# Order of the first loads and of the first vector work in a decoder layer on eight cores: v weights, column set-up, bound sigmoid

## The diff under test

GpSimd issues weight parts 0 and 1 at the start, parts 2 and 3 after the bias of tile 1, and the first z part after the bias of tile 6; before it issued all five at the start. VectorE computes the statistics of tiles 0 and 1 before it waits for the transposed parameters, and the columns that follow from the sigmoid come after all tiles. ScalarE normalises tiles 0 and 1 before it copies the transposed convolution state, and takes the bound's sigmoid after the last v copy. TensorE waits for the two set-up results after the first tile's transposes.

```diff
@@ tensor_program
-            e.wait_ge(sct_a, 1)
-            e.wait_ge(vec_c, 1)
             for t in range(NLN + 3):
                 if t < NLN:
                     ln0_T(t)
+                if t == 0:
+                    e.wait_ge(sct_a, 1)
+                    e.wait_ge(vec_c, 1)
@@ scalar_program
-            e.wait_ge(lb_d, 1)
-            act(oml, oml, AF.Sigmoid).then_inc(lb_a)
+            ln0_norm(0)
+            ln0_norm(1)
             e.wait_ge(sct_t, 1)
             act(scT.rearrange("p j s -> p (j s)"), ps[:, 0, 0:256], AF.Copy).then_inc(sct_a)
-            ln0_norm(0)
-            ln0_norm(1)
...
                 for n in v_step(t - 1):
                     v_evac(n)
+            e.wait_ge(lb_d, 1)
+            act(oml, oml, AF.Sigmoid).then_inc(lb_a)
             e.wait_ge(cols_d, 1)
@@ vector_program
+            ln0_stats(0)
+            ln0_stats(1)
             e.wait_ge(vec_t, 1)
...
             tensor(oml, lp[:, 1, :], lp[:, 0, :], ALU.subtract).then_inc(lb_d)
+            ln0_gain(0)
+            for t in range(2, NLN):
+                ln0_stats(t)
+                ln0_gain(t - 1)
+            ln0_gain(NLN - 1)
             e.wait_ge(lb_a, 1)
             scalar(omlf, oml, flag, ALU.mult).then_inc(omlf_d)
             scalar(noml, oml, -1.0, ALU.mult)
             e.wait_ge(omlf_d, 1)
             scalar(nomlf, omlf, -1.0, ALU.mult).then_inc(cols_d)
-            ln0_stats(0)
-            for t in range(1, NLN):
-                ln0_stats(t)
-                ln0_gain(t - 1)
-            ln0_gain(NLN - 1)
             e.wait_ge(masks, 4)
@@ gpsimd_program
-            load_units(0, U_ZP + 1)
+            load_units(0, 2)
...
             for t in range(NLN):
                 ln0_bias(t)
+                if t == 1:
+                    load_units(2, 4)
+                elif t == 6:
+                    load_units(U_ZP, U_ZP + 1)
             load_units(U_ZP + 1, U_OWN + 3)
```

## What the kernel has to compute

```
xp = _layernorm(concatenate([meta, x_prompt]), ln0_g, ln0_b)
proj = x @ w_in                      # 2048 x 7168
q, zf, v, g, gate_b, gate_c, xin = split(proj)
logf = logaddexp(log(lb), log1p(-lb) + log_sigmoid(zf + b_f))
k = (1 - lb) * sigmoid(-(zf + b_f))
S_t = diag(f_t) S_{t-1} + k_t v_t^T ;  o_t = S_t^T q_t      # chunkwise
o_a = o * rsqrt(mean(o^2) + eps) * gnorm_g * silu(g)
y_b = gate_b * conv3(gate_c * xin)
h = layernorm(ALPHA * x + concatenate([o_a, y_b]) @ w_o)
out = layernorm(ALPHA * h + (silu(h @ w_gate) * (h @ w_up)) @ w_down)
```

## Where the time went without the edit

| what | value |
|---|---|
| times of three runs | 2017.8, 2045.55, 2267.39 us |
| profiled execution, its time | 2019.82 us |
| profiled execution, span of the slowest core | 2018.2 us |
| TensorE busy | 1810.2 us, 90% of the span |
| share of the chain that ended last on TensorE | 79% |
| mean granted TensorE clock, all cores | 0.960 to 0.965 |
| issue of the ln0_b load | 2.45 us |
| GpSimd's weight loads, first 230 us | 13 parts, 38.7% of 16 DMA engines |
| end of the v matmuls (line 504) | 199.6 us |

### Profiler output for the unedited kernel

The page is one execution under the profiler, slowest core; times in us unless marked ns, Lnnn a source line. Parts: engine busy times, 40 slices in busy tenths (PEclk is TensorE's granted clock), DMA queues, the critical chain, the costliest instruction groups (busy, mean ns, idle before and its releaser), DMA issues.

```text
span 2018.2 us, 30613 instructions; the slowest of 8 cores (2006.6 to 2018.2 us)
## 1 busy us (share of the span) xinstructions
PE 1810.2 (90%) x12049; PEld 1131.7 (56%) x12049; DVE 892.7 (44%) x1357; ACT 460.3 (23%) x772; POOL 413.0 (20%) x208
## 2 busy tenths in 40 slices
PE   1899776999999987977879999999999999999986
PEld 1798443565656556865544545455555656555632
DVE  4662445444444438565035454423425151523158
ACT  3673444333333322035000000000000000000023
POOL 4463110111111117437510000000000000000015
PEclk9899878999999998998989999999999999999998
DMA  9632854787888669806456767553543553544413
GB/s 205 150 130 30 74 46 39 63 73 69 71 71 72 57 125 226 117 1 74 73 110 113 140 111 135 105 99 48 84 76 50 84 67 59 84 71 55 84 52 147
DMA packets 298704, 178.81 MB, mean 89 GB/s; under 512 B 142905, under 2 KB 287473, under 8 KB 293299
## 3 DMA queue, kind: packets, MB, share of 16 engines
q0 software_dynamic: 257792, 115.35, 48.7%
q1 hardware_dynamic: 40481, 61.11, 9.8%
q10 hardware_dynamic: 292, 0.40, 0.1%
HBM read 274.22 MB, written 17.97 MB: 145 GB/s over the span
## 4 chain that ended last, share of the span: by engine, by line
PE 79%; DVE 7%; issue 6%; ACT 3%; DMA 3%; POOL 1%; another core or an unknown queue 0%; DVEq 0%; ACTq 0%; POOLq 0%; SPq 0%
PE ps L760 16%; PE ps L763 16%; PE ps L678 15%; PE ps L800 15%; PE ps L504 6%; PE ps L720 5%; PE ps L661 2%; ACT arC L813 2%; DVE arC L1100 2%; DMA arC<-xp 1%; DMA slots<-w_o 1%; DVE arC L1178 1%; DVE arC L1135 1%; PE ps L621 1%; POOL rsamp L1535 1%
## 5 line engine op out<-in xcount | busy, mean ns | idle before, releaser
L678 PE MATMUL ps<-arB,slots 128*128 128x363 bf16 (+1 forms) x2304 | 384.2, 324 | 0.4 <-ACT arC L813 0.4
L1100 DVE TENSOR_TENSOR arA<-misc,ps 128x363 bf16<-128x363 f32 x132 | 70.3, 533 | 577.0 <-ACT misc L813 577.0
L678 PEld LDWEIGHTS ps<-arB,slots 128*128 128x128 bf16 x2304 | 225.3, 100 | 134.6 <-issue 19.0
L813 ACT ACTIVATE misc<-ps 128x363 f32<-128x363 f32 (+4 forms) x149 | 69.1, 465 | 888.8 <-PE ps L763 886.7
L1100 DVE TENSOR_TENSOR arC<-arC,ps 128x512 f32<-128x512 f32 x320 | 218.6, 686 | 88.3 <-PE ps L800 66.2
L800 PE MATMUL ps<-slots,arA 128*128 128x512 bf16 (+1 forms) x1008 | 249.3, 381 | 1.3 <-DVE arC L1100 1.1
L760 PE MATMUL ps<-arB,slots 128*128 128x363 bf16 (+1 forms) x1296 | 216.2, 321 | 19.4 <-DVE arA L1100 18.5
L763 PE MATMUL ps<-arB,slots 128*128 128x363 bf16 (+1 forms) x1200 | 197.3, 318 | 0.0
L760 PEld LDWEIGHTS ps<-arB,slots 128*128 128x128 bf16 x1296 | 126.2, 99 | 96.3 <-issue 24.6
L800 PEld LDWEIGHTS ps<-slots,arA 128*128 128x128 bf16 (+1 forms) x1008 | 95.3, 99 | 131.2 <-issue 28.6
L800 PE MATMUL ps<-arA 128*128 128x512 bf16 (+1 forms) x576 | 153.7, 380 | 12.8 <-DMA slots<-w_down 8.5
(11 more groups left out here) (164 smaller groups left out, 1830.3 us busy)
## 6 DMA issues: line engine op xcount, KB each, us to landing
slots<-w_in POOLq DMA_DIRECT2D x55, 512.0 KB, 9.7
arC<-xo SPq DMA_DIRECT2D x16, 1024.0 KB, 8.3
slots<-w_down POOLq DMA_DIRECT2D x14, 1024.0 KB, 11.5
slots<-w_gate POOLq DMA_DIRECT2D x13, 1024.0 KB, 14.2
slots<-w_up POOLq DMA_DIRECT2D x12, 1024.0 KB, 10.2
arA<-w_up POOLq DMA_DIRECT2D x9, 1024.0 KB, 10.1
arC<-xp SPq DMA_DIRECT2D x8, 1024.0 KB, 9.3
arA<-w_gate POOLq DMA_DIRECT2D x8, 1024.0 KB, 14.6
```

Source lines behind the costliest of these rows:

```text
L678: ins = e.matmul(ps[:, gi, 0:c1 - c0], lhsT=wv[:, k, :], rhs=xnT[:, k, c0:c1], start=(k == 0), stop=(k == KC - 1))
L813: return e.activation(out=out, in_=in_, func=func, bias=bias, scale=scale)
L1100: return e.tensor_tensor(out=out, in0=in0, in1=in1, op=op)
```

## Measured

About level: a run takes 0.4% less time than it did.

With the change the kernel takes 2013.29 us (median of 20 runs; 2020.91 us before). The ratio of the two is 0.996, with a 95% interval of 0.9947 to 0.9973: 8 us less. The medians take in a few runs in which one die ran at a lower clock; the ratio leaves those out.

The account below looks back on a forecast made before the run. The prediction took tile 4's transposes, held up by the early input path, as the bound: 6.8, 4 and 2.4 us won, 13 in sum, less about 3 given back, net 10, so 2008 us from 2017.8, range 1998 to 2030.

Parts of the forecast that it names:

- What bounds the kernel there: First 75 us: tile 4's transposes (73.6 us before) count; TensorE is busy without a gap from 90 us.
- The first bias, 6.8 us: Start of the input layer norm: bias start at 19.4 us, not 26.2, waiting for the ln_b load; 6.8 us won.
- The load of tile 3, 4 us: Load of x for tile 3: meets two weight parts, not five; 6.5 us for 10.7, 4 won.
- The load of tile 5, 2.4 us: Load of x for tile 5: meets parts 2 and 3, issued near 29 us; 9 for 11.4, 2.4 won.
- the sum: Gains before tile 4's transposes: first bias 6.8, load of tile 3 4, load of tile 5 2.4; 13 us.
- my mechanism for a slower kernel: v stage: parts 2 and 3 land after 65 us, TensorE stalls and at a lower clock; kernel takes 2025 us.
- Given back, 3 us: After bias 6, near 75 us: the z part slows two loads while the input path has little lead; about 3 us.
- The late sigmoid costs nothing: End of the v stage: the sigmoid falls under the first z matmuls and costs nothing.
- the 10 forecast: Whole kernel: net gain of 10 us, 0.5%, which nothing later should absorb.

Follow-up runs that it names:

- the load order alone and no lull: Weight parts 2 and 3 issued after the bias of tile 0, not tile 1, against the kernel with the changed load order alone; 2018.54 us, one timed run.

## Looking back

### Why the prediction was right, and where its terms were off

The main cause is the earlier start of the input layer norm. The first bias begins at 18.67 us and not at 25.50 (mean of the cores), because the first statistics no longer wait behind the transposed parameters and ScalarE's first norm no longer waits behind a sigmoid with a table load of its own. With the order on the compute engines alone, loads as before, the first matmul of the stage behind v (the first z matmul) came at 194.33 us, and at 193.42 with the whole change (200.56 before); the kernel's time was 0.9974 of before, and 0.996 with all of it. With the order of the weight loads alone it came at 196.32 us. So the compute order is the larger part whichever is counted first: 6.2 us alone and 2.9 on top of the load order, for 4.2 and 0.9 of the load order.

- **What bounds the kernel there: right in the main.** I had argued from the chain of waits that the time of tile 4's transposes sets the end of the v stage, and that nothing later takes the gain back. They came 6.4 us earlier, the first z matmul 7.1, and the kernel 8 us. But that TensorE is busy without a gap from 90 us held only before: with the change it was idle for 1.5 us between 90 and 120 us on the profiled core, and there the chain ran over loads of x until 100 us.
- **The first bias, 6.8 us: right, 6.8 measured.** It was also right that the load of ln_b becomes what it waits for: VectorE was done with the first gain at 16.2 us, the load landed at 18.13, the bias began at 18.27.
- **The load of tile 3, 4 us: wrong, 0.5 measured (10.96 to 10.51).** This is the step that failed: I had priced the load by the number of parts issued, two and not five. With all five issued at the start and only the compute order changed, it took 10.42 us, no more than with two. And the same change issues this load 7 us earlier, fully beside parts 0 and 1, which land at 41 us. With the load order changed alone, so that the load was still issued near 30 us, it did take 7.93 us. I had priced the two halves apart and added them.
- **The load of tile 5, 2.4 us: wrong, 0.4 measured (11.69 to 11.28).** Parts 2 and 3, issued near 32 us, were in flight beside it until 63 us. With them left out it took 6.45 us, 4.8 us less.
- **Not in the sum: a wait for part 3.** In the whole change every core waited for it, until 63 or 64 us, 1.4 to 5.7 us long (before, two cores did, for 2.2 us). On the profiled core the bias of tile 4 was done at 65.15 us and the transposes started at 66.54, behind the matmuls that had waited. In the mean of the cores 1.2 us lay between the two, for 0.3 before, so the wait, with the lower clock behind it, cost 0.9 us. It was my mechanism for a slower kernel (parts 2 and 3 landing late), to which I had given 17 us (2025 for 2008 us).
- **Not forecast: 1.8 us won between tiles 4 and 5.** Before, tile 5's transposes came 10.0 us after tile 4's, now 8.2.

The clock is behind that last point: on no core did TensorE wait between the two, before or after. Windows show it (the last three figures are the granted clock, the DMA share and GB/s). The first two are of the kernel before, core 1; TensorE had just waited 6.75 us for the bias of tile 4:

```profile
70.00:75.00 5.00, 1.39 (x14) 1.42 (x15) 4.72 (x5) 4.58 (x7) 3.33 (x1) 0.50 0.11 18
75.00:80.00 5.00, 5.00 (x42) 4.25 (x40) 1.68 (x4) 2.87 (x4) 4.32 (x1) 0.81 0.51 195
```

The others are of the kernel after, core 7, where the last wait, 2.87 us long, had ended at 63.37 us:

```profile
63.30:65.30 2.00, 1.93 (x10) 1.24 (x11) 1.93 (x4) 0.37 (x1) 1.85 (x1) 0.50 0.00 0
66.50:67.60 1.10, 1.10 (x20) 1.05 (x19) 1.10 (x1) 0.92 (x3) 0.00 (x0) 1.00 0.63 141
65.00:70.00 5.00, 5.00 (x50) 4.07 (x48) 2.89 (x4) 3.71 (x6) 1.78 (x2) 0.89 0.60 197
70.00:75.00 5.00, 5.00 (x54) 4.54 (x52) 2.47 (x4) 1.85 (x3) 2.90 (x1) 1.00 0.21 39
```

Before, the transposes of tile 4 ran at a granted clock of 0.50, the lower level of 1.2 GHz, and took 1.86 us; after, they started at 66.54 us, ran at 1.00, the higher level, and took 1.07. The stretch at the lower level had not gone, but lay ahead of them: the 16 matmuls that had waited for part 3 took 3.24 us on this core, for 1.91 before. So the 1.8 us won here and the 0.9 us lost to part 3 belong together.

- **Given back, 3 us: 1.1 measured.** From tile 5's transposes to the first z matmul took 117.46 us before and 118.54 after. With the z part issued after the last bias it took 117.76, so that part is most of it, 0.8 us as far as single executions can tell.
- **The late sigmoid costs nothing: right.** On the profiled cores the v copies were followed by the first z matmul after the same 0.94 us of waiting as before.

The sum, then: the start and the two loads give 6.8, 0.5 and 0.4 us, of which 6.4 arrive at tile 4 (part 3 takes 0.9, and 0.4 are not traced); plus 1.8, minus 1.1, is 7.1 for the 10 forecast. The direction and the path were right, and the loads were overrated by 5.5 us. That the total came so near is in part luck: 1.9 us less than forecast were given back, and the 1.8 us of the clock were in no term. In absolute time I had also started from 2017.8 us, the fastest of three runs, while 20 runs have their median at 2020.91: 3.1 us of the distance between 2008 and 2013.29.

What stays open: whether the deferral moves the kernel's time at all on top of the compute order. It is 0.9 us at the first z matmul, and the intervals of the two ratios overlap. Open too is why, with the load order alone and no lull, the load of tile 3 was still 2.0 us shorter than before.

### What to carry to other kernels

Two changes that relieve the same chain need not add up: here 6.2 and 4.2 us apart were 7.1 together. Price the second on the timeline that the first one leaves. A load issued earlier also meets what was in flight earlier. Look ahead of a pipeline's first tile for small set-up work that waits on a late small load or a table of ScalarE, and put it where the engine would idle anyway; but follow the gain to the end, for of 3.9 us at the start 1.3 were left at the end of the v stage and none could be seen in the kernel's time. Deferring a transfer helps a load beside it most where the engines really run dry meanwhile; look for the lull in the DMA share of the windows.

### What the runs showed of the hardware

- A 1 MB load of x, to the start of its statistics, took 10.3 to 11.7 us beside weight parts that GpSimd's queue casts (tiles 3 and 5 before and with the whole change, the compute order alone or the z part last; means of the cores), 6.45 us in the place of tile 5 without them.
- The 1 MB weight parts landed in the order of their issue, some 10 us apart (29.5, 39.1, 51.8 and 61.7 us before). The first landed 27.9 us after its issue with four parts issued behind it, and 27.8 us with one.
- After a wait of 6.75 us TensorE's next matmul instructions ran at the lower level of its clock (0.50 from 73.6 us on core 1); the window of 75 to 80 us, in which TensorE was busy throughout, was a mixture (0.81).
